# VectorE's order around B12-B22 in the second pair of the down projection: behind the first additions, not ahead

## The diff under test

In the second pair (j = 1) VectorE's list has the additions of m2 before B12-B22, not behind it. The first pair keeps its order. No other engine has `bdiff1` in its list.

```diff
             for j in range(2):
-                o += [("bdiff1", s, j), ("phase", s, j, "m2")] + ([("aboth", s)] if j == 0 else []) + [("phase", s, j, "m5"), ("phase", s, j, "m3")]
+                o += [("bdiff1", s, 0), ("phase", s, 0, "m2"), ("aboth", s)] if j == 0 else [("phase", s, 1, "m2"), ("bdiff1", s, 1)]
+                o += [("phase", s, j, "m5"), ("phase", s, j, "m3")]
                 o += ([("adiff2", s)] if j == 0 else []) + [("phase", s, j, "m1")] + ([("adiff1", s)] if j == 0 else [])
```

## What the kernel has to compute

```python
x = layer_norm(ALPHA * x + mix, ln1_g[l], ln1_b[l])
# squared-ReLU MLP
hdn = jnp.square(jax.nn.relu(jnp.einsum('bsd,df->bsf', x, w_up[l])))
ff = jnp.einsum('bsf,fd->bsd', hdn, w_down[l])
x = layer_norm(ALPHA * x + ff, ln2_g[l], ln2_b[l])
```

## Where the time went without the edit

| what | value |
|---|---|
| median of three timed runs | 3070.03 us |
| lowest and highest of the three | 2678.66 and 3088.08 us |
| profiled execution | 2690.19 us |
| its span, slowest core (core 5) | 2688.7 us |
| spans of the 8 cores | 2646.4 to 2688.7 us |
| PE (TensorE) busy | 2568.1 us, 96% |
| DVE (VectorE) busy | 1676.4 us, 62% |
| POOL (GpSimd) busy | 388.6 us, 14% |
| granted TensorE clock, core 5 | 0.985 |
| DMA traffic | 313.34 MB, mean 117 GB/s |

### Its profile

One profiled execution on the slowest core, in us unless ns is written; L12 is line 12 of the kernel. 1 busy time (PEld: TensorE's weight loads), 2 busy tenths in 40 slices (PEclk: granted clock), 3 DMA queues, 4 the chain that ended last, 5 costly groups with the idle time before them and its releaser, 6 DMA issues.

```text
span 2688.7 us, 39171 instructions; the slowest of 8 cores (2646.4 to 2688.7 us)
## 1 busy us (share of the span) xinstructions
PE 2568.1 (96%) x13552; PEld 1269.0 (47%) x13552; DVE 1676.4 (62%) x2135; ACT 828.6 (31%) x1633; POOL 388.6 (14%) x348
## 2 busy tenths in 40 slices
PE   6999999999999999999998999899999999999988
PEld 3445674444444444444443677344444444444433
DVE  3643544676856866856457444566776676676648
ACT  3334645332204204204203554423402502501500
POOL 2100000000330330330100000000051051051000
PEclk9999999999999999999999999999999999999999
DMA  9773446636486486486668555753677467467452
GB/s 148 120 126 67 81 79 141 153 64 126 86 170 106 82 174 105 82 174 105 134 119 177 79 84 97 151 130 63 123 126 149 86 123 151 87 121 149 91 126 110
DMA packets 92430, 313.34 MB, mean 117 GB/s; under 512 B 34768, under 2 KB 53840, under 8 KB 60880
## 3 DMA queue, kind: packets, MB, share of 16 engines
q0 software_dynamic: 52992, 236.50, 52.5%
q1 hardware_dynamic: 39248, 74.34, 8.9%
HBM read 467.08 MB, written 23.07 MB: 182 GB/s over the span
## 4 chain that ended last, share of the span: by engine, by line
PE 82%; DVE 6%; DMA 5%; issue 3%; ACT 2%; POOL 1%; DVEq 0%; ACTq 0%; POOLq 0%; SPq 0%
PE psum L427 27%; PE psum L675 26%; PE psum L740 16%; PE psum L769 7%; DVE racc L1053 2%; PE psum L492 2%; DMA wring<-w_down 2%; DMA xreg<-w_down 1%; ACT racc L800 1%; DVE racc L1056 1%; DMA y<-racc 1%; POOL spare L1534 1%; DMA wring<-wring 1%; DVE rext L1053 1%; DMA rexu<-w_gate 1%
## 5 line engine op out<-in xcount | busy, mean ns | idle before, releaser
L1053 DVE TENSOR_TENSOR racc<-racc,psum 128x1024 f32<-128x1024 f32 (+1 forms) x368 | 375.5, 1053 | 258.2 <-PE psum L740 110.0
L427 PE MATMUL psum<-xreg,wring 128*128 128x512 bf16 x1792 | 404.0, 383 | 15.3 <-ACT racc L800 11.1
L427 PE MATMUL psum<-wring,xreg 128*128 128x256 bf16 (+1 forms) x2592 | 350.4, 294 | 1.9 <-DVE rexu L1056 1.9
L427 PEld LDWEIGHTS psum<-wring,xreg 128*128 128x128 bf16 x2592 | 250.4, 98 | 93.3 <-issue 15.1
L427 PEld LDWEIGHTS psum<-xreg,wring 128*128 128x128 bf16 x1792 | 174.5, 99 | 224.1 <-issue 30.1
L1004 ACT COPY misc<-psum 128x512 f32<-128x512 f32 x58 | 34.0, 586 | 640.9 <-PE psum L675 633.8
L675 PE MATMUL psum<-xreg,spare 128*128 128x512 bf16 x928 | 219.2, 379 | 0.0
L740 PE MATMUL psum<-spare,xreg 128*128 128x512 bf16 x768 | 183.9, 401 | 28.2 <-DVE racc L1053 19.1
L675 PE MATMUL psum<-xreg,wring 128*128 128x512 bf16 x928 | 209.8, 379 | 0.0
L1053 DVE TENSOR_TENSOR spare<-wring 128x1024 bf16<-128x1024 bf16 (+1 forms) x186 | 162.4, 877 | 67.7 <-DMA wring<-w_down 54.7
L740 PE MATMUL psum<-wring,xreg 128*128 128x512 bf16 x768 | 169.7, 379 | 2.9 <-DVE xreg L1053 2.9
(11 more groups left out here) (153 smaller groups left out, 3267.1 us busy)
## 6 DMA issues: line engine op xcount, KB each, us to landing
wring<-w_up POOLq DMA_DIRECT2D x64, 1024.0 KB, 13.5
wring<-w_down POOLq DMA_DIRECT2D x60, 1024.0 KB, 10.2
wring<-w_gla POOLq DMA_DIRECT2D x26, 1024.0 KB, 10.4
wring<-wring POOLq DMA_DIRECT2D x24, 1024.0 KB, 8.7
racc<-x_own SPq DMA_DIRECT2D x16, 1024.0 KB, 15.0
y<-racc SPq DMA_DIRECT2D x15, 1024.0 KB, 4.0
rext<-r_saved SPq DMA_DIRECT2D x12, 1024.0 KB, 8.2
xreg<-xT_prev POOLq DMA_DIRECT2D x16, 512.0 KB, 22.3
```

What stands on the lines that cost most here:

```text
L427: ins = h.matmul(out, lhsT=lhs(kc), rhs=rhs(kc), start=kc == 0, stop=kc == 15)
L1053: return h.tensor_tensor(out, in0, in1, op)
```

## On the chip

The kernel now needs 1.1% less time.

The changed kernel is faster: the ratio of its executions to those of the kernel before is 0.9886, 95% interval [0.9855, 0.9917], from two executions of each, about 31 us of 2686. Its four times are 2649.7, 2653.81, 2727.13 and 3135.15 us, median 2690.47; before they are 2678.66, 2693.71, 3070.03 and 3088.08, median 2881.87.

The account below looks back on a forecast made before the run. TensorE was taken to bound the kernel where the change acts; six waits before m3 of about 4.6 us make 27.6, of which 25 us were expected off 2679 to 2690, giving about 2659 us, range 2642 to 2680.

Parts of the forecast that it names:

- The additions ahead fit into idle time: Second pair: m2's four additions fill VectorE's idle wait for w_down, done by about 756.7, before the landing at 757.33.
- Six waits are worth 25 us: TensorE before m3, six places a core: waits of about 4.6 us make 27.6 us, some shorter; 25 us off expected.
- The wait is all that a place costs: TensorE at m3: only the 4.6 us wait ahead of it was counted as vanishing, nothing for m3's own matmuls.
- The difference is held up by the w_down tile alone: VectorE's B12-B22, second pair: waits until the w_down tile lands, begins at 757.33 and ends near 761.0.
- The time that the 25 us come off: Whole kernel: executions of 2679 to 2690 us were the start, giving about 2659 us, 1% faster.
- The strongest way to be slower: Additions delay differences with landed tiles; accumulating DMA and w_up loads about 5 us late, six places: 2715 us; over 2% slower 0.03.

## Looking back

### Why the prediction was right in its cause, short in size and wrong in its range

The forecast was 25 us less, by taking six waits before m3 away; measured were about 31 us, ratio 0.9886 [0.9855, 0.9917]. The main cause is the one that it named: VectorE stood before B12-B22 with m2's banks already full behind it, and m3 could not start until four additions had followed. TensorE lost 64.2 us less 41.5, 22.7 us, so in six places on the mean core, and loses 1.3 after the change. With the order left as it was and only the wait for the w_down tile taken away (the difference read two tiles that had long been there), the kernel took 0.9910 of the time before; with the change in one pass the waits went in that pass alone.

**The additions ahead fit into idle time.** Right. In the first stage of the slowest core they ran at 754.46 and 757.91, as their banks filled, and ended ahead of the tile's landing at 760.98; over its six places VectorE waited 3.6 us for w_down where it had waited 54.7. They were not ahead of the landing everywhere, as the forecast had it: in 34 of the 48 places of all cores the tile lay there by the time they ended, and the difference followed at once, 2.6 us behind m5's start. It still ended within m5.

**Six waits are worth 25 us.** Right in size. On the mean core 21.4 us of waits fell away; between the slowest core before and the slowest after it was 27.6 (29.1 less 1.5). The rows that it quoted, 24.5 us in 8 and 10.9 in 4, were twelve waits and not six: six of them, 7.2 us, stand before m1 in the first pair, and the change left them.

**The wait is all that a place costs.** This step failed: the forecast put the matmuls behind the wait at nothing. It priced the 4.6 us in which TensorE stood and let m3 run in 7 us behind it. In the kernel before, the granted clock fell in the 4.6 us wait and m3 ran in part at 1.2 GHz: 32 matmuls in 9.8 us at a mean clock of 0.69. On the mean core this was 49.8 us for six m3, where 41.6 are needed after the change: 8.2 us beside the 21.4 of waits, together 29.6 of the 32.2 us by which the mean span fell. In a second profile of the kernel before, six m3 took 47.1 us, so there the term is 5.5. The slowest core before had it worst, 29.1 us of waits and 14.2 in m3: the six stretches from m5 to m1 took 126.3 us there and 84.4 on the slowest core after, 41.9 us less, where the two spans are 40.8 apart. The sign was in the row that the forecast quoted: 9.37 us for 29 matmuls of m3 beside 7.07 for 32 of m5.

When TensorE was given 16 repeated matmuls in the wait, m3 took 6.9 us at clock 1.00 with the same late additions beside it, so the clock it was. The time did not fall (1.0031 [0.9994, 1.0068]), since the added work filled what it saved; that the half clock costs time is read from the rows, where m1 starts as soon as m3's matmuls are through, and no run took it away alone. The Trainium skill, in "TensorE: Matmul & The Clock Gate", section "HAM oscillation — how this bites in real kernels", counts half of a throttled stretch as lost; the trace agrees: a mean clock of 0.69 over m3's 9.8 us is 3.0 us lost by that rule, and m3 took 2.9 us more than 6.9.

**The difference is held up by the w_down tile alone.** Incomplete. The forecast took its 3.79 us as work; alone it takes 2.28. The rest is GpSimd's sum B11+B22, which runs at the same time: where VectorE came while the sum ran, it ended 2.15 us after the sum's end, or slipped in ahead of the last of its four operations and the sum took 10.4 us and not 8.4. With the wait for the tile gone, the five cases with GpSimd 0.16 to 0.22 us ahead took 10.29 to 10.36 us. The Trainium skill, in "SBUF — State Buffer", section "SBUF: two separate sides", calls the port pair that the two engines share an exclusive lock, held for the whole instruction of whichever starts first, with the other blocked; the trace agrees that the later one stands, and in those five cases it stood through four instructions of GpSimd. The forecast of m3's start was hardly hurt: in 37 of 48 places m3 now has no wait, and in the others it waits 0.1 to 2.2 us.

**The time that the 25 us come off.** This step failed too, and it put the range beside the measured median. The sum started from executions of 2679 to 2690 us, although the three timed runs of the kernel before already went from 2678.66 to 3088.08 us, median 3070.03. Two of the four executions after took 2649.7 and 2653.81 us, inside the range of 2642 to 2680; the others took 2727.13 and 3135.15, and the median of all four, 2690.47, is outside. That spread is in no term of the sum, and it is there with the old order and with the new.

**The strongest way to be slower,** late accumulating DMAs and w_up loads behind a difference whose tile has landed already, had its condition in those 34 places, but did not come: in the first stage of the slowest core GpSimd issued the DMA at 765.84, 0.6 us behind the difference, and the stretch from m3 to m1 is 6.9 us in 47 of 48 places. The w_up loads were not looked at by themselves, but the mean span fell by more than the waits and m3 account for.

### What to carry to other kernels

In an in-order queue, work that may have to wait, on a DMA or on another engine, belongs behind work that is ready and on which the bounding engine depends; what to count is the queue behind the wait, not the wait. Price a TensorE wait by the rows on both sides of it: compare the time of the matmuls behind it with that of the same count elsewhere, as part of the cost may lie there. And read an operation's own length from its shortest instance, since a long one may hold a wait for another engine that no releaser shows.

### What the runs showed of the hardware that was not expected

VectorE's bf16 subtraction of two SBUF tiles and GpSimd's addition of two SBUF tiles never got on side by side, by their times. In the 48 second-pair places of the kernel before, the difference ended 2.1 to 2.2 us after the end of GpSimd's four additions in 25, about 2 us ahead of it in 22, with the additions then 10.4 us long and not 8.4, and began behind their end in one. In the five cases of 10.29 to 10.36 us, where the difference waited for no tile, VectorE stood through all four of GpSimd's operations, not only the first. VectorE's additions from PSUM were not held: in that same kernel, at 750.02 on core 0, they ran beside GpSimd's sum in 2.35 us for two, as they take alone.

Waits of TensorE of like length did not always bring the clock down. With two additions of m2 ahead of the difference and two behind it, 9.4 us from m5 to m3, a wait of 2.5, was followed by an m3 of 8.6 us on core 0 in the first stage and by one of 6.9 on core 3 in the second. In the changed kernel the one wait of 2.2 us, on core 1 in the first stage, had an m3 of 8.6 us behind it. What decides is not shown here. The loss differs from one execution to the next for both reasons: of 31.1 and 23.8 us in two profiles of the kernel before, 4.6 of the difference are in the waits and 2.6 in m3.
